# Recurrence of a hybrid decoder layer: three-column copies on GpSimd, and measured durations in the order of the last recurrence

**Profiler page.** One profiled execution on the slowest core, in us unless ns is written; L12 is line 12 of the kernel. 1 busy time (PEld: TensorE's weight loads), 2 busy tenths in 40 slices (PEclk: granted clock), 3 DMA queues, 4 the chain that ended last, 5 costly groups with the idle time before them and its releaser, 6 DMA issues.

```text
span 2233.8 us, 44855 instructions; the slowest of 8 cores (2222.4 to 2233.8 us)
## 1 busy us (share of the span) xinstructions
PE 2189.1 (98%) x14530; PEld 1012.6 (45%) x14530; DVE 1547.7 (69%) x3118; ACT 1318.3 (59%) x2359; POOL 631.2 (28%) x601
## 2 busy tenths in 40 slices
PE   8899999999999999999999999999999999999999
PEld 3455444444444444444444444444444444444444
DVE  4688587878777786687777767767767766664322
ACT  5676667676767675565656656656556565562111
POOL 5877455444444450011011101102101101111100
PEclk9999999999999999999999999999999999999999
DMA  9899645657675346465455545546545554534543
GB/s 290 189 231 175 137 103 138 114 132 134 135 126 115 105 155 222 153 198 173 155 176 176 185 171 171 180 147 204 178 146 198 175 176 152 180 126 168 166 165 122
DMA packets 132771, 365.33 MB, mean 164 GB/s; under 512 B 12565, under 2 KB 42430, under 8 KB 113216
## 3 DMA queue, kind: packets, MB, share of 16 engines
q1 hardware_dynamic: 126208, 330.48, 45.8%
q0 software_dynamic: 6336, 31.98, 10.8%
HBM read 324.08 MB, written 90.25 MB: 185 GB/s over the span
## 4 chain that ended last, share of the span: by engine, by line
PE 85%; issue 4%; DMA 4%; DVE 3%; POOL 2%; ACT 1%; SPq 1%; DVEq 0%; ACTq 0%; POOLq 0%
PE bank L525 79%; PE bank L1227 6%; DMA k_s<-s_kstr 1%; POOL s_ssq L525 1%; DMA s_xs<-x 1%; DMA s_qkcol<-qk_col 1%; SPq L530 1%; DMA s_t1r<-t_s 1%; DMA outT<-s_x1T 0%; DVE s_acc L525 0%; DVE s_cv L525 0%; DVE s_tmpo L525 0%; DVE s_ii L525 0%; POOL s_ss L525 0%; ACT L525 0%
## 5 line engine op out<-in xcount | busy, mean ns | idle before, releaser
L525 ACT ACTIVATE s_PT<-bank 128x512 bf16<-128x512 f32 (+2 forms) x1120 | 551.9, 569 | 353.8 <-PE bank L1227 257.2
L525 PE MATMUL bank<-s_h2T,s_wsl 128*128 128x512 bf16 x2048 | 503.7, 379 | 0.7 <-DVE s_h2T L525 0.3
L525 PE MATMUL bank<-s_uT,s_wsl 128*128 128x512 bf16 x2048 | 496.4, 379 | 0.0
L525 DVE TENSOR_TENSOR s_tmpo<-bank,s_sel 128x260 f32<-128x260 f32 (+1 forms) x432 | 177.7, 411 | 178.0 <-PE bank L525 170.4
L525 PEld LDWEIGHTS bank<-s_Vr,s_PT 128*128 128x128 bf16 x4144 | 205.5, 97 | 183.3 <-issue 81.8
L525 ACT ACTIVATE s_rl<-bank 128x512 f32<-128x512 f32 x256 | 154.5, 606 | 200.4 <-PE bank L525 189.1
L525 PEld LDWEIGHTS bank<-s_h2T,s_wsl 128*128 128x128 bf16 x2048 | 179.6, 98 | 195.3 <-issue 30.1
L525 PEld LDWEIGHTS bank<-s_uT,s_wsl 128*128 128x128 bf16 x2048 | 179.2, 98 | 195.1 <-issue 29.2
L525 PE MATMUL bank<-s_Vr,s_PT 128*128 128x65 bf16 x4144 | 239.2, 194 | 6.5 <-DVE s_tmpo L525 3.5
L525 POOL TENSOR_TENSOR s_uT<-s_rl 128x512 bf16<-128x512 f32 x80 | 87.2, 1090 | 546.7 <-ACT s_rl L525 546.6
L525 DVE TENSOR_TENSOR s_acc<-s_acc,s_tmpo 128x260 f32<-128x260 f32 (+1 forms) x432 | 202.2, 468 | 30.6 <-DVE s_tmpo L525 1.4
(11 more groups left out here) (151 smaller groups left out, 3008.8 us busy)
## 6 DMA issues: line engine op xcount, KB each, us to landing
s_wsl<-wff_s SPq DMA_DIRECT2D x128, 1024.0 KB, 5.3
s_xs<-x SPq DMA_DIRECT2D x32, 512.0 KB, 10.5
wff_s<-wff_p POOLq DMA_DIRECT2D x16, 1024.0 KB, 16.1
s_x1T<-xT SPq DMA_DIRECT2D x64, 256.0 KB, 4.0
outT<-s_x1T SPq DMA_DIRECT2D x64, 256.0 KB, 5.4
t_s<-s_t SPq DMA_DIRECT2D x62, 256.0 KB, 6.4
s_t1r<-t_s SPq DMA_DIRECT2D x56, 256.0 KB, 3.7
s_rmr<-rm_s SPq DMA_DIRECT2D x56, 256.0 KB, 4.4
```

Source lines behind the costliest of these rows:

```text
L525: return P.add(eng, lambda e, m=meth, kw=kw: getattr(e, m)(**kw), reads, writes, cost=c_, lat=lat, fam=fam, tag=tag or (writes[0] if write ...
```

**Timings so far.**

| what | value |
|---|---|
| timed runs | 2234.22, 2509.64 and 2543.01 us |
| profiled execution, its own time | 2235.34 us |
| its span, slowest core | 2233.8 us (cores 2222.4 to 2233.8 us) |
| granted TensorE clock, by core | 0.996 to 0.999 |
| busy, TensorE | 2189.1 us, 98% of the span |
| busy, VectorE | 1547.7 us, 69% |
| busy, ScalarE | 1318.3 us, 59% |
| busy, GpSimd | 631.2 us, 28% |
| TensorE busy in 300 to 800 us | 95.24, 99.06, 99.50, 99.76 and 99.90 us of each 100 |
| TensorE busy in 800 to 900 us | 96.17 us of 100 |
| VectorE busy in 700 to 800 us | 75.56 us of 100 |

**Task.**

```python
xr = causal_depthwise_conv(xr, conv_w[l], conv_b[l])   # y[t] = b + sum_j w[j] * x[t - 3 + j], 4 taps
r = sigmoid(block_diag_linear(xr, w_a, b_a)); i = sigmoid(block_diag_linear(xr, w_i, b_i))
log_a = -8 * r * softplus(-lam); a = exp(log_a)
u = sqrt(-expm1(2 * log_a)) * (i * xr)
h[t] = a[t] * h[t - 1] + u[t]                          # along the sequence of 4096
o_rnn = h * gelu(yr)
merged = g_attn * (o_attn @ w_proj_attn) + g_rnn * (o_rnn @ w_proj_rnn)
x = x + merged @ w_out
x = x + square(relu(rmsnorm(x) @ w_ff1)) @ w_ff2
```

**Change tried.** The copy of the three columns of history goes from VectorE to GpSimd, in all chunks but the first (56 copies). Four kinds of operation get other costs in the scheduler: two of VectorE in the recurrence and the s_ss additions of GpSimd, each only in the last stage (`between` and `later` are given only there), and the s_orn products of the last group.

```diff
-                    op("vector", "tensor_copy", ["xr%d:m" % ct], ["xr%d:h" % ct], out=xr[ct][:, 0:3], in_=xr[ct][:, CH:CH + 3])
+                    op("gpsimd", "tensor_copy", ["xr%d:m" % ct], ["xr%d:h" % ct], out=xr[ct][:, 0:3], in_=xr[ct][:, CH:CH + 3])
...
-                op("vector", "scalar_tensor_tensor", ["ii%d" % r, "rr%d" % r], ["ii%d" % r], out=ii[r], in0=ii[r], scalar=1.0, in1=rr[r], op0=ALU.add, op1=ALU.mult)
-                op("vector", "tensor_tensor", ["ii%d" % r, "cv%d" % r], ["cv%d" % r], out=cv[r], in0=ii[r], in1=cv[r], op=ALU.mult)
+                op("vector", "scalar_tensor_tensor", ["ii%d" % r, "rr%d" % r], ["ii%d" % r], cost=950.0 if between is not None else None, out=ii[r], in0=ii[r], scalar=1.0, in1=rr[r], op0=ALU.add, op1=ALU.mult)
+                op("vector", "tensor_tensor", ["ii%d" % r, "cv%d" % r], ["cv%d" % r], cost=900.0 if between is not None else None, out=cv[r], in0=ii[r], in1=cv[r], op=ALU.mult)
...
-                op("gpsimd", "tensor_tensor", ["ii%d" % r, "gq%d" % r], ["orn%d" % so], out=orn[so], in0=ii[r], in1=gq[r], op=ALU.mult)
+                op("gpsimd", "tensor_tensor", ["ii%d" % r, "gq%d" % r], ["orn%d" % so], cost=1700.0 if (c, g) == (NCH - 1, 1) else None, out=orn[so], in0=ii[r], in1=gq[r], op=ALU.mult)
...
-                        op("vector" if dt_ == 7 else "gpsimd", "tensor_tensor", ["sqt%d" % q_, "ss"], ["ss"], out=ss, in0=ss, in1=sqt[q_], op=ALU.add)
+                        op("vector" if dt_ == 7 else "gpsimd", "tensor_tensor", ["sqt%d" % q_, "ss"], ["ss"], cost=1500.0 if later is not None and dt_ < 7 else None, out=ss, in0=ss, in1=sqt[q_], op=ALU.add)
```

**Estimate beforehand.** TensorE was taken to bound the kernel; 1 to 2 us from bank waits and 1 to 2 us from the last recurrence sum to 2 to 4 us off 2235 us, giving 2232 us, range 2223 to 2245 us.

**Outcome.** The kernel needs nearly the same time, 0.38% less.

| | before | after |
|---|---|---|
| median | 2236.39 us (6 runs) | 2225.33 us (6 runs) |
| profiled execution, its own time | 2235.34 us | 2225.64 us |
| its span, slowest core | 2233.8 us | 2223.8 us |

The ratio of after to before is 0.9962, 95% interval 0.9951 to 0.9973: 8.5 us less, 6.0 to 11.0 us. The medians are over all executions, while the ratio leaves out those in which the cores of one die show a lower clock.

What follows compares the result with a forecast made beforehand.

Steps and rivals of the forecast that it cites:

- Only a wait that TensorE itself feels can shorten the time: Whole kernel: TensorE is busy 98% of the span; its explained waits between 200 and 1000 us add up to 16.7 us.
- 19 us were forecast: GpSimd, over 600 us of the recurrence: the 56 copies cost it perhaps 0.3 us each, 19 us, fitting its idle time.
- the bank waits that it could cure are 5.7 us in all; I count 1 to 2 us of them: Recurrence, 200 to 1000 us: moving copies off VectorE shortens TensorE's waits for banks emptied late (s_t) by 1 to 2 us.
- VectorE's own saving: VectorE in the recurrence: 56 copies go, each 155 ns at the median, one 1249 ns; some 9 to 10 us saved.
- The new costs: Last recurrence: changed order saves at best the 2.4 us s_orn wait and 0.9 us of the norm; 1 to 2 counted.
- The way to the other side: Recurrence: late GpSimd copies hold ScalarE's bank copy; TensorE stands 0.3 us for each of 56; about 2252 us; no own chance.

**Why the prediction was right in direction and range, and too small in size.**

**The main cause.** The larger part of the gain, 4.9 of 8.5 us, is TensorE's waits for banks that VectorE emptied late. The recurrence runs in sixteen groups of four channel tiles; in the fourth to the fourteenth, four three-column copies in a row stood on VectorE between two products (s_t) that free a bank TensorE is about to write. With the copies alone moved to GpSimd the kernel took 0.9978 of the time before, and the recurrence, from its second to its sixteenth group, 502.5 instead of 507.1 us, as after the whole change. With the copies left on VectorE but placed behind those products this stretch took 503.2 us; with useless copies put back at the old places, which held VectorE longer than the real ones, 513.4 us.

**The range held because it was wide.** The forecast was 2 to 4 us less and the measured gain 8.5 us. The range of 2223 to 2245 us reached 12 us below the 2235 us of the kernel before, and the median of 2225.3 us lies near its lower end. The direction follows from the mechanism that was named; the place within the range does not.

**"Only a wait that TensorE itself feels can shorten the time": right.** GpSimd took 21.6 us of new work (19 us were forecast) and the kernel became faster, because neither TensorE nor ScalarE came to wait for the copies: GpSimd still had 111.7 us idle before the products s_orn.

**The term that was mis-sized: "the bank waits that it could cure are 5.7 us in all; I count 1 to 2 us of them".** It measured 4.6 us. Two things were missed. Nothing but VectorE's load was set against the waits; but VectorE's order was there to be read, and the copies lay directly between two s_t products. In the fourth group 1.84 us of them stood in front of a bank for which TensorE then waited 1.44 us, and with the copies gone that group became 1.55 us shorter. With the copies gone the waits on s_t fell from 5.7 to 1.7 us. And 5.7 us was no upper limit: a matmul of 512 columns is drawn 0.38 us long, while the starts of back-to-back ones are 0.22 us apart, as TensorE's timeline of the kernel before shows in the fourth group (the wait of 1.79 us is for the product ahead of the copies, that of 1.44 us for the one behind them):

```profile
368.77 0.38 PE L525 MATMUL bank<-s_cvb,s_wbdi 128*128 128x512 bf16 x1
368.98 0.38 PE L525 MATMUL bank<-s_cvb,s_wbda 128*128 128x512 bf16 x1
369.20 0.38 PE L525 MATMUL bank<-s_cvb,s_wbdi 128*128 128x512 bf16 x1
371.37 0.38 PE L525 MATMUL bank<-s_cvb,s_wbda 128*128 128x512 bf16 x1 [1.79 <-DVE s_t L525]
...
373.61 0.38 PE L525 MATMUL bank<-s_cvb,s_wbdi 128*128 128x512 bf16 x1 [1.44 <-DVE s_t L525]
```

A gap in the row of waits begins where the drawn end is, so each wait is about 0.16 us longer than listed (an estimate from these two numbers), and gaps shorter than that are not listed at all. In 500 to 800 us TensorE seemed 99.5% busy and more, and yet each group from the sixth to the fourteenth became 0.11 to 0.48 us shorter.

**VectorE's own saving, "9 to 10 us": too small as well.** The median of 155 ns hid a mean of 297 ns over 52 copies, which overlap and kept VectorE busy for 12.1 us. The longest took 1249 ns, and the four together that stood between the two s_t of the fourth group, with GpSimd at work beside them, 1.84 us.

**The new costs, "1 to 2 us" off the last recurrence: not shown.** With the new costs alone the ratio was 0.9993, 95% interval 0.9979 to 1.0006. The forecast took the listed waits of 2.4 and 0.9 us there as the most that could be saved. TensorE did need 3.0 us less from the sixteenth group to the MLP, but with 4 score matmuls and 12 of the matmuls behind them (some 0.8 us, an estimate) left for later, and it took 2.9 us more from there to the end; the rest of that loss stays open. A shorter way to a point that has less work in front of it is not yet a gain.

**The way to the other side, GpSimd reaching the copies late and holding up ScalarE's copy out of the bank, did not come about.** It was priced at 0.3 us of TensorE for each of 56 copies. The copies took 186 ns at the median on GpSimd, no wait of ScalarE for them is in the trace, and there is time for them: the copies at 371 us in the kernel before are for the sixth group, which begins at 421.6 us on that core. Even 13.0 us of such waits of ScalarE, in the run with the copies later on VectorE, left TensorE's stretch within 0.7 us of the changed kernel's.

**What stays open.** The parts give 0.9978 and 0.9993, together 6.5 us less; the whole change measured 8.5 us, 6.0 to 11.0. The intervals overlap, so no more than these two parts is needed, but what the remaining 2 us are was not tried. Executions scatter by as much: from the first MLP matmul to the end, the kernel after and the one with the costs alone have the same order on TensorE and took 1352.3 and 1354.2 us (medians of 8 cores). And in the two profiled executions 1.9 us (mean of 8 cores) of the difference lie ahead of the first changed instruction.

**What to carry to other kernels.**

When a nearly full TensorE waits for a bank, read the order of the engine that empties it: short instructions that nobody needs for a long time, standing in front of the one that frees the bank, can cost a wait each time. Four copies that kept VectorE from that one for 0.65 us cost TensorE 0.11 to 0.48 us in each of nine groups, and 1.55 us where they kept it for 1.75 us. Moving them to a later place on their own engine brought 3.9 of the 4.6 us that another engine brought in this stretch; that it shortens the whole kernel is not shown (2235.3 us in the profiled execution). And check a saving at one point against the work that is left behind that point.

**What the runs showed of the hardware that was not expected.**

A copy of three float32 columns took VectorE from 153 to 1249 ns in the kernel before, for the same form. GpSimd's timeline, 366 to 376 us, kernel before, shows what ran beside the four copies that took 1.84 us from 371.04 us on:

```profile
369.98 1.57 POOL L525 CAST s_cvb<-s_cv 128x512 bf16<-128x512 f32 x2 [2.66 <-DVE s_cv L525]
371.52 1.26 POOL L525 TENSOR_TENSOR s_mst<-s_t,s_t1x 128x512 bf16<-128x512 f32 x1
```

Over all 8 cores of that execution, 112 of the 448 copies took more than 0.25 us. Each of them began 0.04 to 0.12 us after a GpSimd operation had begun and ended 0.02 to 0.03 us after that one ended. Of the shorter ones only 8 had ended before a GpSimd operation that was under way when they began, one on each core, beside a small operation on s_ssq. So a copy that began beside a GpSimd operation on 512 columns was held until that one ended. On GpSimd the same copies took 178 to 719 ns, 411 in the mean. The Trainium skill, page "Perfetto Trace Analysis", section "Optimizing Scalar/DVE Operations", says that the two engines share an SBUF read port, which a VectorE operation that uses both ports locks, so that moving work from one to the other might not help. The held copies fit such sharing, though no run here isolates the port as their cause; that moving the work doesn't help is not borne out here, since moving the copies alone brought 4.9 us.

The granted clock in the last recurrence, 820 to 860 us, was below full speed on all 8 cores of the kernel before (0.91 to 0.96), where TensorE waits 2.4 us for s_orn in one piece, and on 3 of 8 with the costs alone, where that wait is 1.7 us. Core 3 of the kernel before (busy us by engine, granted clock, DMA share, GB/s):

```profile
820.00:860.00 40.00, 36.30 (x187) 15.27 (x186) 32.08 (x46) 21.86 (x34) 15.75 (x11) 0.96 0.57 183
```

and core 3 with the costs alone:

```profile
820.00:860.00 40.00, 36.18 (x195) 15.90 (x193) 33.58 (x47) 22.25 (x35) 16.78 (x12) 1.00 0.57 185
```

TensorE is busy for as long in both, but issues 195 instead of 187 matmuls (the forms differ a little): at 0.96 part of the stretch ran at 1.2 instead of 2.4 GHz. With the copies alone, where the wait of 2.4 us is still there, 3 of 8 cores kept the full clock, and after the whole change, where it is 1.7 us, only 2 of 8 did, so the length of this wait doesn't decide it.
